# A state-space scan computed channel by time in a hybrid mixer layer, with x turned and a group's norm spread ahead of the first gate projection

### What is the reference?

```python
def ssd_chunked(xh, dt, a, bm, cm):
    ...
    xdt = (xh * dt[..., None]).reshape(b, nc, q, g, r, p)
    da = (dt * a).reshape(b, nc, q, g, r)
    ...
    da_cs = jnp.cumsum(da, axis=2)
    causal = jnp.tril(jnp.ones((q, q), dtype=bool))[:, :, None, None]
    seg = da_cs[:, :, :, None] - da_cs[:, :, None, :]
    decay = jnp.exp(jnp.where(causal, seg, -jnp.inf))
    cb = jnp.einsum("bclgn,bcsgn->bclsg", cc, bc)
    y_diag = jnp.einsum("bclsgr,bcsgrp->bclgrp", cb[..., None] * decay, xdt)
    decay_to_end = jnp.exp(da_cs[:, :, -1:] - da_cs)
    chunk_states = jnp.einsum("bclgn,bclgrp->bcgrpn", bc, xdt * decay_to_end[..., None])
    chunk_decay = jnp.exp(da_cs[:, :, -1])
    # state_{c+1} = chunk_decay_c * state_c + chunk_states_c; entering = the state at a chunk's start
    ...
    y_off = jnp.einsum("bclgn,bcgrpn->bclgrp", cc, entering) * jnp.exp(da_cs)[..., None]
    return (y_diag + y_off).reshape(b, s, h, p)

def ssd_branch(z, xbc, dt_raw, conv_w, conv_b, dt_bias, a_log, d_skip, norm_g, w_out):
    xbc = jax.nn.silu(causal_depthwise_conv(xbc, conv_w) + conv_b.astype(xbc.dtype))
    ...
    y = ssd_chunked(xh, dt, a, ...)
    y = (y + d_skip.astype(F32)[:, None] * xh).reshape(b, s, D_INNER)
    yg = (y * jax.nn.silu(z.astype(F32))).reshape(b, s, N_SSM_GROUPS, D_INNER // N_SSM_GROUPS)
    yg = yg * lax.rsqrt(jnp.mean(yg * yg, axis=-1, keepdims=True) + EPS)
    yg = (yg.reshape(b, s, D_INNER) * norm_g.astype(F32)).astype(z.dtype)
    return yg @ w_out
```

### Which lines change?

The scan's output is computed channel by time at once. For every head and chunk, x times dt is the stationary operand (128x64) and the mixing matrix the moving one (128 time steps); for chunks 1 to 3 the entering state is a second such matmul into the same PSUM, against C scaled by the exp of the running sum, so that 56 matmuls make a group. The matmuls with the triangle, the masked da, the separate 128x512 products with the state, the tiles of y by time, their turning and its copies are gone. The running sums are turned once early in the kernel, stored to DRAM, and 2 MB per group are read back, broadcast over the partitions; VectorE subtracts the position's own sum and clamps at zero in front of exp. The skip uses a column per channel. Every x, B, C and z unit now goes through two PSUM banks, three states are kept, the loops over groups are unrolled, and silu of z is taken straight from PSUM. PE's order in a group: x and B units with the norm's sums of the group before in between, the C unit, the norm's spread, the turning of x, the first z unit, the turning of B and C times B, two z units, the chunk states, the last z unit, and the scan.

```diff
@@ -230,26 +218,24 @@
         w_uv = WC[:, 1280:1792].rearrange("p (r n) -> p r n", r=RT)
         ynT, at_local = part(0, D_INNER // P, S)
-        xsT, at = part(at_local, 6, S)
-        conv, at = part(at, 2, S)
+        conv, at = part(at_local, 2, S)
+        xend, at = part(at, 2, S)
+        c_exp3, at = part(at, GH, P)
+        nrm, at = part(at, 2, S)
+        assert at == at_local + 4096
+        xsT, at = part(at, 6, S)
         xdt, at = part(at, TT, S)
-        xend, at = part(at, 2, S)
-        decay, at = part(at, 2, 4, P)
-        da_tri, at = part(at, 2, 4, P)
-        mix_m, at = part(at, 4, 4, P)
-        y, at = part(at, TT, S)
+        csb, at = part(at, TT * GH, P)
         assert at <= 21504
+        c_exp = [part(12 * S, GH, P)[0], part(14 * S, GH, P)[0], c_exp3]
         sz = WD[:, 0:2048].rearrange("p (c n) -> p c n", c=TT)
-        state = WD[:, 2048:2560]
-        tmp = WD[:, 2560:3072]
+        states = [WD[:, 2048:2560], WD[:, 2560:3072], state3[:]]
         b_tok = WD[:, 3072:3584]
         cb = WD[:, 3584:4096].rearrange("p (c l) -> p c l", c=TT)
         ssm_land = [WC[:, 2048:3072], WC[:, 3072:4096]]
         ssm_units = [(b[:, at:at + 1024], b[:, at + d:at + d + 1024]) for b, at, d in
                      ((unit01, 0, 1024), (unit01, 2048, 1024), (split_cd, 0, 1024))]
-        norm_by = xend[:, 1]
-        norm_diag = conv[:, 1].rearrange("p (c t) -> p c t", c=TT)
+        norm_diag = nrm[:, 1].rearrange("p (c t) -> p c t", c=TT)
         def parts(buf, at, kn):
             return buf[:, at:at + kn * S].rearrange("p (k s) -> p k s", k=kn)
...
+            def load_cs(g):
+                sp.dma_start(csb, cs_dram[g:g + 1].rearrange("o c h l -> o (c h) l").broadcast_to([P, TT * GH, P])).then_inc(sem("cs_loaded"), 16)
+            sp.wait_ge(sem("cs_stored"), 16 * TT)
+            for g in range(GROUPS):
+                for u in range(2 if g == 0 else 0, SSM_UNITS):
+                    if u == 4:
+                        if g == 0:
+                            sp.wait_ge(sem("head_done"), HEADS_N * TT)
+                        else:
+                            sp.wait_ge(sem("y_done"), 4 * g)
+                        load_cs(g)
                     sp.wait_ge(sem("unit_low"), SSM_UNITS * g + (SCU + u - 1))
                     load_ssm(g, u)
             def load_unit(m, u):
                 sp.dma_start(land[u], t["w_units"][m]).then_inc(sem(f"unit{u}_loaded"), 16)
-            sp.wait_ge(sem("x_ready"), TT * GROUPS)
+            sp.wait_ge(sem("conv_ready"), 6 * GROUPS)
...
+            for g in range(GROUPS):
+                if g:
+                    gate_y(g - 1)
+                ssm_unit(g, 3)
+                if g:
+                    square_y(g - 1, 0, 1)
+                ssm_unit(g, 4)
+                if g:
+                    square_y(g - 1, 2, 3)
+                ssm_unit(g, 5, 6)
+                if g:
+                    norm_y(g - 1)
+                ssm_unit(g, 7, 8)
+                if g:
+                    scale_y(g - 1)
+                end_state(g, 0)
+                end_state(g, 1)
+                ssm_unit(g, 9)
+                end_state(g, 2)
+                if g < GROUPS - 1:
+                    ssm_unit(g + 1, 0, 1, 2)
+                else:
+                    merge_unit(MGU, 0)
+                    merge_unit(MGU + 1, 1)
+            gate_y(GROUPS - 1)
+            square_y(GROUPS - 1, 0, 1, 2, 3)
...
+            pe.wait_ge(sem("sums_taken"), 2)
...
-            def ssm_unit(g, u, bank):
+            def ssm_unit(g, u):
+                if u >= 2 and u < 8:
+                    pe.wait_ge(sem("conv_out"), 6 * g + u - 1)
+                elif u >= 8:
+                    pe.wait_ge(sem("z_ready"), 4 * g + u - 7)
+                elif g:
+                    pe.wait_ge(sem("z_ready"), 4 * g + u - 1)
                 pe.wait_ge(sem("unit_low"), SSM_UNITS * g + (SCU + u + 1))
-                products(bank, ssm_units[SLOT[u]], (hH, hL))
...
             def norm_sums(g):
-                pe.wait_ge(sem("y_squared"), g)
-                bank = pair(g, "n", 0)
+                pe.wait_ge(sem("y_squared"), g + 1)
+                pe.wait_ge(sem("state_ready"), 3 * g + 3)
                 for c in range(TT):
-                    ins = pe.matmul(bank[:, c:c + 1], conv[:, 0, c * P:(c + 1) * P], ones[:, 0:1], start=True, stop=True)
-                ins.then_inc(sem("pair_done"), 1)
+                    ins = pe.matmul(psum[6][:, c:c + 1], nrm[:, 0, c * P:(c + 1) * P], ones[:, 0:1], start=True, stop=True)
+                ins.then_inc(sem("norm_done"), 1)
             def norm_spread(g):
-                pe.wait_ge(sem("diag_ready"), g)
-                pe.matmul(pair(g, "n", 1)[:], ones[:], conv[:, 1], start=True, stop=True).then_inc(sem("pair_done"), 1)
-            def turn_y(g):
-                pe.wait_ge(sem("diag_taken"), g * 4 + 4)
-                pe.wait_ge(sem("yn_ready"), g * 3 + 1)
-                for j in range(4):
-                    bank = pair(g, "y", j)
-                    for c in range(TT):
-                        ins = pe.transpose(bank[:, c * P:(c + 1) * P], y[:, c, j * P:(j + 1) * P], ident[:])
-                    ins.then_inc(sem("pair_done"), 1)
-            def scan_group(g, first=False):
-                def gate_z(j):
-                    ssm_unit(g, 6 + j, pair(g, "z", j)[:])
-                def sums(k):
-                    pe.wait_ge(sem("tri_ready"), g * 8 + k + 1)
-                    pe.matmul(pair(g, "s", k)[:], tri_gt[:], da_tri[:, k % 2].rearrange("p h l -> p (h l)"),
-                              start=True, stop=True).then_inc(sem("pair_done"), 1)
-                gate_z(0)
-                gate_z(1)
-                pe.wait_ge(sem("conv_ready"), g * 6 + 6 + 2)
+                pe.wait_ge(sem("diag_ready"), g + 1)
+                pe.matmul(psum[7][:], ones[:], nrm[:, 1], start=True, stop=True).then_inc(sem("norm_done"), 1)
+            def turn_xs(g):
+                if g:
+                    pe.wait_ge(sem("y_out"), 4 * g)
+                pe.wait_ge(sem("conv_ready"), 6 * g + 4)
                 for c in range(TT):
                     for j in range(4):
-                        ins = pe.transpose(psum[c][:, j * P:(j + 1) * P], xsT[:, j, c * P:(c + 1) * P], ident[:])
-                    ins.then_inc(sem("x_ready"), 1)
+                        ins = pe.transpose(psum[2 + c][:, j * P:(j + 1) * P], xsT[:, j, c * P:(c + 1) * P], ident[:])
+                    ins.then_inc(sem("xs_turned"), 1)
+            def turn_b(g):
+                pe.wait_ge(sem("conv_ready"), 6 * g + 6)
+                if g:
+                    pe.wait_ge(sem("norm_taken"), 2 * g - 1)
                 for c in range(TT):
-                    ins = pe.transpose(psum[4][:, c * P:(c + 1) * P], xsT[:, 4, c * P:(c + 1) * P], ident[:])
-                ins.then_inc(sem("b_turned"), 1)
+                    ins = pe.transpose(psum[6][:, c * P:(c + 1) * P], xsT[:, 4, c * P:(c + 1) * P], ident[:])
+                ins.then_inc(sem("xs_turned"), 1)
+                if g:
+                    pe.wait_ge(sem("norm_taken"), 2 * g)
...
-                    if c in (0, 2):
-                        gate_z(2 + c // 2)
-                    if c < TT - 1:
-                        sums(2 * c + 2)
-                        sums(2 * c + 3)
-                        if c == 2 and not first:
-                            norm_sums(g)
-                        pe.wait_ge(sem("xend_ready"), g * 3 + c + 1)
-                        if c == 0:
-                            pe.wait_ge(sem("btok_ready"), g + 2)
-                            pe.wait_ge(sem("cb_ready"), g + 2)
-                    if c > 0:
-                        pe.wait_ge(sem("state_ready"), g * 3 + c)
-                        pe.wait_ge(sem("off_taken"), g * 3 + c)
-                        pe.matmul(psum[4][:], xsT[:, 5, c * P:(c + 1) * P], state, start=True, stop=True).then_inc(sem("off_done"), 1)
-                    if c < TT - 1:
-                        pe.matmul(psum[5][:], b_tok[:, c * P:(c + 1) * P], xend[:, c % 2], start=True, stop=True).then_inc(sem("state_done"), 1)
-                    pe.wait_ge(sem("m_ready"), g * 8 + 2 * c + 2 + 2)
-                    pe.wait_ge(sem("xdt_ready"), g * 4 + c + 1)
-                    for h in range(GH):
-                        ins = pe.matmul(psum[c][:, h * HEAD:(h + 1) * HEAD], mix_m[:, (2 * c + h // 4) % 4, h % 4, :],
-                                        xdt[:, c, h * HEAD:(h + 1) * HEAD], start=True, stop=True)
-                    ins.then_inc(sem("diag_done"), 1)
-                if not first:
-                    norm_spread(g)
-            project_group(0)
-            scan_group(0, first=True)
...
+            def end_states(g):
+                for c, bank in enumerate((6, 7, 5)):
+                    if c == 0:
+                        pe.wait_ge(sem("btok_ready"), g + 1)
+                    if c == 1:
```

(261 more changed lines are left out.)

215 lines of the change are left out of this document (55 added, 160 removed).

### Where does the old version spend its time?

One profiled execution on the slowest core, in us unless ns is written; L12 is line 12 of the kernel. 1 busy time (PEld: TensorE's weight loads), 2 busy tenths in 40 slices (PEclk: granted clock), 3 DMA queues, 4 the chain that ended last, 5 costly groups with the idle time before them and its releaser, 6 DMA issues.

```text
span 1512.8 us, 18353 instructions
## 1 busy us (share of the span) xinstructions
PE 1366.3 (90%) x6042; PEld 1030.5 (68%) x6042; DVE 719.4 (48%) x1262; ACT 597.5 (39%) x919; POOL 557.4 (37%) x385
## 2 busy tenths in 40 slices
PE   7799999998999989998879999999994699999991
PEld 4456886555777767676658888788642588888870
DVE  3647901444444354543460110410024599999984
ACT  0232222666333314323332222422002488888871
POOL 1514997000444665845785444344100100000003
PEclk9987999999999989989789999999997799999995
DMA  5110221010211112021003222334328499999944
GB/s 206 66 42 28 98 83 53 25 52 0 84 43 70 56 42 83 28 70 54 28 32 135 90 96 78 131 120 152 149 104 319 162 373 402 412 415 417 418 162 181
DMA packets 36580, 210.18 MB, mean 139 GB/s; under 512 B 3904, under 2 KB 4288, under 8 KB 30144
## 3 DMA queue, kind: packets, MB, share of 16 engines
q1 hardware_dynamic: 33088, 197.15, 34.1%
q0 software_dynamic: 3456, 12.58, 2.2%
HBM read 193.46 MB, written 16.25 MB: 139 GB/s over the span
## 4 chain that ended last, share of the span: by engine, by line
PE 57%; issue 20%; DVE 11%; POOL 7%; ACT 2%; DMA 2%; SPq 0%; DVEq 0%; POOLq 0%; ACTq 0%
PE bank L772 8%; PE bank L773 7%; PE bank L774 7%; POOL unit L509 4%; PE bank L1080 4%; PE bank L1082 4%; PE bank L1081 4%; PE bank L1034 4%; PE bank L744 3%; DVE arena L1598 2%; PE bank L1094 2%; PE bank L1096 2%; PE bank L1095 2%; DVE small L1596 2%; PE bank L983 2%
## 5 line engine op out<-in xcount | busy, mean ns | idle before, releaser
L509 POOL TENSOR_TENSOR unit<-arena,unit 128x1024 fp32r<-128x1024 f32 x56 | 140.6, 2513 | 149.1 <-ACT unit L1172 149.1
L772 PE MATMUL bank<-split_a,unit 128*128 128x512 f32 x416 | 168.8, 406 | 8.9 <-POOL unit L509 7.1
L773 PE MATMUL bank<-split_b,unit 128*128 128x512 f32 x416 | 165.4, 398 | 0.0
L774 PE MATMUL bank<-split_a,unit 128*128 128x512 f32 x416 | 165.0, 397 | 0.0
L1703 DVE MEMSET small<- 128x1 f32 x24 | 1.4, 59 | 258.1 <-PE bank L774 257.7
L1172 ACT ACTIVATE unit<-arena 128x1024 fp32r<-128x1024 f32 x56 | 59.1, 1058 | 132.5 <-PE bank L774 94.8
L703 POOL DMA_INDIRECT arena<-h_dram,token_of x16 | 18.0, 1124 | 248.5 <-PE bank L1065 209.6
L1080 PE MATMUL bank<-moe_hi,moe_hg 128*128 128x512 f32 x256 | 102.5, 400 | 4.0 <-DVE moe_hg L1862 2.0
L1082 PE MATMUL bank<-moe_w,moe_hg 128*128 128x512 f32 x256 | 100.6, 393 | 0.0
L1081 PE MATMUL bank<-moe_hi,moe_hg 128*128 128x512 f32 x256 | 100.3, 392 | 0.0
L772 PEld LDWEIGHTS bank<-split_a,unit 128*128 128x128 f32 x416 | 80.5, 194 | 28.1 <-POOL unit L509 7.0
(11 more groups left out here) (325 smaller groups left out, 3186.6 us busy)
## 6 DMA issues: line engine op xcount, KB each, us to landing
arena<-in_w_units SPq DMA_DIRECT2D x56, 512.0 KB, 3.4
WC<-in_w_ssm SPq DMA_DIRECT2D x40, 512.0 KB, 3.4
WA<-in_w_gate SPq DMA_DIRECT2D x8, 2048.0 KB, 12.9
WB<-in_w_up SPq DMA_DIRECT2D x8, 2048.0 KB, 11.1
WC<-in_w_down SPq DMA_DIRECT2D x8, 2048.0 KB, 11.1
gatedT<-in_w_gate SPq DMA_DIRECT2D x8, 2048.0 KB, 12.8
oT<-in_w_up SPq DMA_DIRECT2D x8, 2048.0 KB, 11.4
arena<-in_w_down SPq DMA_DIRECT2D x8, 2048.0 KB, 11.2
```

The costliest lines, as they stand in the source:

```text
L509: pool.tensor_tensor(low, src, high.bitcast(F32), ALU.subtract).then_inc(sem("unit_low"), 1)
L772: pe.matmul(bank, wh[:, w], high[:, k, :], start=first and k == 0, stop=False)
L773: pe.matmul(bank, wh[:, w], low[:, k, :], start=False, stop=False)
L774: ins = pe.matmul(bank, wl[:, w], high[:, k, :], start=False, stop=last and k == KT - 1)
```

### How long did it take before?

| what | value |
|---|---|
| median of 3 runs | 1517.52 us (1515.99 to 1520.22) |
| the profiled execution | 1514.77 us, span 1512.8 us |
| PE busy | 1366.3 us (90%) |
| VectorE busy | 719.4 us (48%) |
| ScalarE busy | 597.5 us (39%) |
| GpSimd busy | 557.4 us (37%) |
| mean granted clock of TensorE | 0.944 of full |
| chain that ended last | PE 57%, issue 20%, VectorE 11%, GpSimd 7%, ScalarE 2%, DMA 2% |

### What was expected?

PE was taken to bound each group (busy 84.7 of 91 us): 16.7 us less work, 4 us of new wait, net 12.5, 50 for four groups; the end gives 2, early turning costs 1. Forecast 1467 us, range 1440 to 1496.

### What happened to the run time?

The edit saved 3.9% of the run time.

The changed kernel takes 1459.22 us (median of 4, 1448.39 to 1464.59), the kernel before 1516.76 us (median of 4). The ratio is 0.9608, with a 95% interval of 0.955 to 0.9665: faster by 57.5 us. The profiled execution of the changed kernel is its fastest, 1448.39 us with a span of 1446.6 us, so the two traces differ by 66.2 us.

What follows compares the result with a forecast made beforehand.

Steps and rivals of the forecast that it cites:

- PE's work per group: Scan-stage group: 23.8 us of PE work goes, 56 matmuls at 7.1 us come, so PE loses 16.7 us.
- The period: Scan-stage group: shorter by a net 12.5 us, 50 us for four groups.
- The wait: Turning of x behind the C unit: PE waits an estimated 4 us for subtractions, clamps, last exp and fourth silu.
- The VectorE term: Ahead of the fourth silu of x: eight subtractions and clamps at 1.7 us, 13.7 us, against at most 12 on PE.
- The idle time that was left as it was: Scan-stage group before the change: PE idle for 6.3 of 91 us, assumed to stay.
- One step of the argument: Scan-stage group: PE, busy 84.7 of 91 us, bounds the kernel, so its work is what counts.
- The rival: Scan stage: 2 MB broadcast and slow VectorE work set each group at 95 us, 1530 us in all; slower had 0.07.
- The ends: Stage's end, without turning and copying y, may give 2 us more; the early turning costs about 1.

### Why was the prediction right?

It forecast 1467 us (1440 to 1496) from 1517.5; measured were 1459.2 us, 7.8 less. (The forecast's own sum has a slip of no weight: 16.7 less 4 is 12.7 us a group, and it went on with 12.5.)

**The main cause is PE's work per group, and it is shown.** The prediction took the time-by-channel products, triangle sums, products with the state and turning of y (23.8 us of busy time a group) away from PE and put 56 half-height matmuls at 7.1 us in their place: 16.7 us less. The two traces show 14.7 us less (258.6 to 214.45 us over three groups), though the 56 took only 6.3 us. The term was 2 us too large for two reasons. The busy times of the old rows were added up although matmuls overlap. And they hold a stretch at half clock behind a wait, in the group's last chunk:

```profile
552.99 3.67 PE L983 MATMUL bank<-arena 128*128 128x64 f32 x16 [2.06 <-DVE arena L1664]
```

The same eight matmuls took 1.89 us in the other chunks. The changed kernel has a stretch at half clock too, and there it falls on work that stayed: turning x took 2.9 us of busy time where it took 1.9 before.

When two matmuls of 128x512 were put in front of each unit of the changed kernel, 17.2 us a group, the period rose from 79.6 to 93.5 us and the kernel took 1509.4 us, 0.9966 of the kernel before (0.993 to 1.0003), though all else of the change stayed. Taking three quarters of GpSimd's triangles from the kernel before left it at 0.9991 (0.9958 to 1.0024), so GpSimd's relief by itself gives nothing.

**The period was right: 79.6 us for a forecast of 91.7 - 12.5 = 79.2.** Over four groups 50 us were forecast. The three full periods and the last group's remainder give 36.2 + 16.1 = 52.3 us in the two traces.

**The wait was foreseen in its cause, and wrong in its place and size.** The prediction held that VectorE's differences, their exps and the fourth silu of x stand one behind the other, and that PE waits for them 4 us at the turning of x. That happens only in the first group (3.93 us). In the others PE stops one step earlier, 6.8 us ahead of the norm's spread (the matmul that lays a group's norm over the partitions), since one more high copy of weights, one more silu and then the norm's power and diagonal on GpSimd queue behind the same exps and the fourth silu. With the spread put behind the first gate unit, 3.07 us remained ahead of the turning of x and the period was 76.9 us. With the differences and exps put behind the convolution of all six tiles, the wait was gone, the period 74.3 us and the kernel 1440.7 us, 0.9485 of before (0.9423 to 0.9547). The VectorE term itself was oversized: the eight operations were priced at 1.7 us each, 13.7 us, from a median of 128x512 products, and took 4.7 + 2.6 = 7.3 us (1.22 us a subtraction, 0.69 a clamp). They ran while GpSimd was idle (0.00 us busy from 474 to 479 us). In the kernel with this work moved, where GpSimd was at work beside part of it, single subtractions took up to 2.50 us.

**The idle time that was left as it was did not stay.** The prediction kept PE's old idle time, 6.3 us a group, and put 4 us on top. The old idle time belonged mostly to waits of the old scan; over the whole stage of the kernel before, the two largest (total, times, longest) were for ScalarE's exp and for VectorE's scaling of the part from earlier chunks:

```profile
PE bank L772 <- ACT arena L1312: 6.8, 4, 4.1
PE bank L977 <- DVE WD L1682: 6.5, 4, 2.1
```

Neither is in the changed kernel. Of the changed kernel's 24.5 us idle in three groups 20.4 are the wait at the spread, which leaves 1.4 us a group where there were 5.5. So idle time rose by 2.7 us a group and not by 4. The period came out near because these errors offset each other, and that part of the hit is luck: 2.0 us a group too much taken off PE, a new wait 2.8 us too short, and 4.1 us of old waits that went and were kept in the sum.

**One step of the argument was too simple.** All work taken off PE was counted as time, on the ground that PE is busy for 84.7 of 91 us. For the whole of the change that came out. For a part it need not: the triangle matmuls alone, cut to a quarter in the kernel before, gave nothing (0.9999, 0.9964 to 1.0034), though PE was busy for 10.1 us less over three groups, because idle time rose by 8.4 us: PE waited longer for ScalarE's exp (10.6 us over the stage in place of 6.8) and for GpSimd's triangles (4.6 in place of 0.3). Swapping the operands alone gave 3.4 us a group. That the change pays in full because it drops the whole chain, from triangle and bank to exp, and not its PE end only, is likely from these waits and not shown by a run. How much of the 12.1 us a group each further part gives was not run.

**The rival did not come about.** It had the 2 MB broadcast and slow VectorE work set each group at 95 us. The read of 2 MB landed 7.3 us after its issue in the second group, VectorE's subtractions started right behind its convolution, and PE had no wait for the B unit's weights.

**The ends.** A gain of 2 us was allowed behind the stage and a cost of 1 ahead of it. Behind the stage the traces show 8.8 us less from the last scan matmul to the mixing projection, and the term was too small. Nearly all of it lies between the last scan matmul and the first matmul of the merge. In the kernel before PE spreads a norm, turns y and waits twice in between:

```profile
751.78 1.97 PE L934 MATMUL bank<-ident,arena 128*128 128x128 f32 x8 [2.30 <-ACT arena L1306]
753.41 0.78 PE L772 MATMUL bank<-split_a,unit 128*128 128x512 f32 x1
```

Its last scan matmul starts at 744.9 us, 8.5 us ahead of the merge; in the changed kernel the two starts are 684.1 and 684.3 us. The 8.7 us less ahead of the stage can't be put down to the change. The changed kernel with the spread put behind the first gate unit has the same program up to its first C times B, as the first group has no norm, and reached it at 433.5 us, where the changed kernel reached it at 419.1; the kernel before did at 427.8. What the early turning of the running sums costs can't be read beside that.

### What carries over to other kernels?

When the smaller side of a product is 64 wide, make it the stationary operand and send the outputs of alternate heads to the two halves of the partitions; here a chunk of eight f32 matmuls went from 1.89 to 1.09 us, and the output came in the layout that the next stage wanted. A busy share of 94% does not say that any matmul taken out is time gained: see first who hands back the bank that it writes and who makes what it reads. And when decay or mask work is to run off the critical engine, look at what queues behind it on ScalarE: moving these differences and exps behind the convolution was worth 5.3 us a group.

### What did the runs show of the hardware?

**Turning the operands round halves the time per record of a 64-wide matmul.** With a 128x128 stationary operand and 64 moving columns, eight matmuls (16 records) of a chunk took 1.89 us, with a 128x64 stationary and 128 moving columns 1.09 us, both at full clock. With the last record's own length (0.27 us) taken off, that is 0.108 and 0.055 us a record. "TensorE: Matmul & The Clock Gate" of the Trainium skill, in "LDWEIGHTS (loading the stationary operand)", has a weight load's time go in proportion to the columns of the stationary operand. In the trace the load is shorter with fewer columns but not in proportion: 192 ns with 128 columns and 137 ns with 64. The Trainium skill's "TensorEngine Tiling (Array Packing)", in "When to Use Tiling", advises just this swap with two column tiles where the moving side is 64 wide or less; the two rows of 1.89 and 1.09 us are this case's measure of it.

**A pause costs more than its own length.** Behind the 6.8 us wait the clock was at half (columns: PE, PEld, DVE, ACT, POOL busy, PEclk):

```profile
474.00:479.00 5.00, 5.00 (x24) 4.16 (x25) 4.97 (x7) 3.15 (x4) 0.00 (x0) 1.00 0.00 0
...
486.70:490.20 3.50, 3.46 (x10) 2.33 (x11) 1.78 (x2) 1.67 (x2) 3.50 (x2) 0.50 0.10 15
```

A granted 1.00 is 2.4 GHz and 0.50 is 1.2 GHz. The spread's records took a median of 1062 ns each here and 592 ns in the kernel with the differences and exps moved, which has no wait there. "TensorE: Matmul & The Clock Gate" of the Trainium skill, in "What's actually happening", says that being throttled is the default and that activity releases it; after this idle stretch the trace agrees.

**The same code ran at either clock in the index scoring.** The kernel before in its profiled execution, and then the changed kernel in the same place:

```profile
118.00:127.90 9.90, 9.34 (x16) 3.57 (x15) 5.03 (x8) 3.31 (x7) 0.29 (x1) 0.50 0.01 2
```
```profile
111.00:120.40 9.40, 8.52 (x24) 3.15 (x22) 7.34 (x12) 5.56 (x11) 0.29 (x1) 1.00 0.08 31
```

Here PE had been working with waits of under 1 us, and the clock still fell to 1.2 GHz in one and not in the other. From its first to its last start the scoring took 23.4 us in the one (104.0 to 127.4) and 17.1 in the other (102.8 to 119.9). The kernel before with its operands swapped ran it at full clock too, and the changed kernel with its exps moved at half, so it isn't the change's. It makes 6.3 of the 8.7 us that lie between the two traces ahead of the stage. Two traces of the same code can differ by more there (419.1 and 433.5 us for the first C times B): compare periods inside the stage, and medians of several runs for the whole.
